# Expert-output stores from another queue, two of five combines of layer 0 from another engine, and an earlier attention output

## The edit

The attention output O of a unit is issued one step after its transposes T instead of two (`OUT_LEAD` 5 becomes `LEAD + 1`, 4), on PE, VectorE and in the plan of the PSUM banks. The store of each expert's output is issued by GpSimd, between its loads of expert rows, instead of by ScalarE. In layer 0 the combine of tiles 3 and 4 leaves PE: ScalarE multiplies the first expert's rows by their gate, and VectorE multiplies the second's by theirs and adds. The banks of the other combines become fixed.

```diff
-OUT_LEAD = 5
-    for step in range(len(UNITS) + OUT_LEAD):
+    for step in range(len(UNITS) + LEAD + 1):
...
-    if 0 <= step - OUT_LEAD < len(UNITS) and output_after(step - OUT_LEAD):
-        out.append(("O", step - OUT_LEAD))
+    if 0 <= step - LEAD - 1 < len(UNITS) and output_after(step - LEAD - 1):
+        out.append(("O", step - LEAD - 1))
...
-COMBINE_AT = [6, 2, 4, 6, 2]
+COMBINE_AT = [4, 0, 2, 4, 0]
...
@@ GpSimd, the experts of a layer
+                        def store(e, b):
+                            wait(pool, ys_out[b], base * 8 + (e - b) * 8)
+                            wait(pool, ys_low, base + e + 1 + CREDIT)
+                            wait(pool, ys_high, base + e + 1 + CREDIT)
+                            pool.dma_start(slots_out(e), ys[:, b, :]).then_inc(ys_out[b], 16)
                         for e in range(3):
                             load(e, e % 2)
                         with pool.Fori(0, NE // 2 - 2) as i:
                             load(2 * i + 3, 1)
+                            store(2 * i, 0)
                             load(2 * i + 4, 0)
+                            store(2 * i + 1, 1)
                         load(NE - 1, 1)
+                        for e in range(NE - 4, NE):
+                            store(e, e % 2)
@@ PE, combine and the end of a layer
-                    lo = combine_at(l, t)
+                    lo = COMBINE_AT[t] * BANK
...
                             first_columns(l + 1, turn + 1)
-                        for t in range(3, TT):
-                            combine(base, turn, t)
+                        else:
+                            for t in range(3, TT):
+                                combine(base, turn, t)
@@ ScalarE, output of an expert and the end of a layer
                     act.activation(ys[:, b, 512:1024], ps[:, lo + 512:lo + 1024], ACT.Copy).then_inc(ys_high, 1)
-                    act.wait_ge(ys_high, base + e + 1 + CREDIT)
-                    act.wait_ge(ys_low, base + e + 1 + CREDIT)
-                    act.dma_start(slots_out(e), ys[:, b, :]).then_inc(ys_out[b], 16)
...
+                        def weighted(t):
+                            act.wait_ge(yg_in[t], base * 2 + 32)
+                            act.activation(y_1st[t], y_1st[t], ACT.Copy, scale=gates[:, 0, t:t + 1]).then_inc(y_first, 1)
                         updated(0)
                         if l + 1 < DEPTH:
+                            weighted(3)
                             normalised(0)
+                            weighted(4)
                             first_columns(l + 1, turn + 2)
@@ VectorE, update(t): x of a tile
-                            lo = combine_at(l, t)
-                            dve.wait_ge(combine_full, turn * TT + (t + 1))
-                            V(y_t, ps[:, lo:lo + D], rows[:, 0, t // TL, :], ALU.mult).then_inc(combine_read, 1)
+                            lo = COMBINE_AT[t] * BANK
+                            if t < 3 or l + 1 == DEPTH:
+                                dve.wait_ge(combine_full, turn * TT + (t + 1))
+                                if l + 1 < DEPTH and t == 2:
+                                    dve.sem_inc(combine_full, TT - 3)
+                                V(y_t, ps[:, lo:lo + D], rows[:, 0, t // TL, :], ALU.mult).then_inc(combine_read, 1)
+                            else:
+                                dve.wait_ge(yg_in[t], base * 2 + 32)
+                                dve.wait_ge(y_first, turn * 2 + (t - 2))
+                                dve.scalar_tensor_tensor(out=y_t, in0=y_t, scalar=gates[:, 1, t:t + 1],
+                                                         in1=y_1st[t], op0=ALU.mult, op1=ALU.add).then_inc(y_chain, 1)
+                                dve.wait_ge(y_chain, turn * 2 + (t - 2))
+                                V(y_t, y_t, rows[:, 0, t // TL, :], ALU.mult).then_inc(combine_read, 1)
```

More of the change, by code:

```diff
@@ L491, in mixer_kernel @@
         combine_full = sem("combine_full")
+        y_first = sem("y_first")
+        y_chain = sem("y_chain")
         combine_read = sem("combine_read")
@@ L532, in acquire @@
             return ps[:, b * BANK:(b + banks) * BANK]
-        def combine_at(l, t):
-            b = plan.where[l + 1, ("hT", 0)][1] if l + 1 < DEPTH else 0
-            return (b + COMBINE_AT[t]) % 8 * BANK
         def place(l, key):
@@ L1912, in _ @@
                             dve.reciprocal(rowinv[:, col], rowsum[:, col]).then_inc(inv_ready.sem, 1)
-                    if step >= OUT_LEAD and output_after(step - OUT_LEAD):
-                        key = output_after(step - OUT_LEAD)
+                    if step > LEAD and output_after(step - LEAD - 1):
+                        key = output_after(step - LEAD - 1)
                         kind, p, t = key
```

## What the kernel has to compute

```python
def layer(x):                                            # DEPTH = 2
    x = x + g1 * mixing(modulate(x, norm1, sh1, sc1))
    return x + g2 * moe_ffn(modulate(x, norm2, sh2, sc2))

def moe_ffn(h, w_router, b_router, w1, w3, w2):          # 16 experts, top 2 of one group
    s = jax.nn.sigmoid((h @ w_router).astype(jnp.float32))
    ...
    gates = jnp.sum(jax.nn.one_hot(idx, N_EXPERTS) * wsel[..., None], axis=-2)
    hid = jax.nn.silu(jnp.einsum('bnd,edf->bnef', h, w1)) * jnp.einsum('bnd,edf->bnef', h, w3)
    return jnp.einsum('bnef,efd->bnd', hid * gates[..., None], w2)

def sdpa(q, k, v):                                       # per head
    p = jax.nn.softmax(q @ k.T * scale)
    return p @ v
```

## Where the time went without the edit

| | before |
|---|---|
| time, median of 3 runs | 1301.75 us (1301.2 to 1307.98) |
| the profiled execution: its time / its span | 1301.75 us / 1300.1 us |
| PE busy | 1135.0 us (87%) |
| DVE / ACT / POOL busy | 435.5 / 263.7 / 253.3 us |
| mean granted TensorE clock | 0.947 |
| chain that ended last | PE 83%, DVE 5%, DMA 5%, issue 3%, POOL 2%, ACT 1% |

### One profiled run, no edit

The page is one execution under the profiler, slowest core; times in us unless marked ns, Lnnn a source line. Parts: engine busy times, 40 slices in busy tenths (PEclk is TensorE's granted clock), DMA queues, the critical chain, the costliest instruction groups (busy, mean ns, idle before and its releaser), DMA issues.

```text
span 1300.1 us, 13017 instructions
## 1 busy us (share of the span) xinstructions
PE 1135.0 (87%) x4234; PEld 590.6 (45%) x4234; DVE 435.5 (34%) x1038; ACT 263.7 (20%) x607; POOL 253.3 (19%) x340
## 2 busy tenths in 40 slices
PE   4999999998994299999599999999999519999965
PEld 0455655554441144444245565555544204444422
DVE  0222112773234033333241112257523413333325
ACT  0321111453010111111041102134601011111111
POOL 1551000530113200000255200044102230000012
PEclk9899999999996599999899999999999759999998
DMA  9959112883007679999755912066300556999945
GB/s 352 312 158 361 35 49 77 311 303 135 0 1 265 244 293 368 366 361 355 266 203 146 376 62 75 33 241 262 97 17 1 226 209 258 355 370 379 353 142 210
DMA packets 61394, 280.37 MB, mean 216 GB/s; under 512 B 9264, under 2 KB 10416, under 8 KB 45472
## 3 DMA queue, kind: packets, MB, share of 16 engines
q1 hardware_dynamic: 31904, 185.63, 38.6%
q0 software_dynamic: 23248, 76.90, 17.5%
q10 hardware_dynamic: 6192, 17.20, 3.3%
HBM read 230.88 MB, written 51.21 MB: 217 GB/s over the span
## 4 chain that ended last, share of the span: by engine, by line
PE 83%; DVE 5%; DMA 5%; issue 3%; POOL 2%; ACT 1%; SPq 0%; POOLq 0%; ACTq 0%; DVEq 0%; PEldq 0%
PE ps L1303 17%; PE ps L1226 11%; PE ps L947 11%; PE ps L1322 9%; PE ps L1010 4%; PE ps L1003 3%; PE ps L948 3%; PE ps L1173 2%; PE ps L1203 2%; PE ps L1292 2%; PE ps L1334 2%; PE ps L1183 2%; PE ps L956 2%; DMA arena<-in_w_ada 2%; DMA expert_in<-arena,pos_i 1%
## 5 line engine op out<-in xcount | busy, mean ns | idle before, releaser
L1303 PE MATMUL ps<-arena 128*128 128x512 f32 x512 | 230.0, 603 | 3.5 <-DVE arena L2029 3.5
L947 PE MATMUL ps<-arena 128*128 128x512 f32 x320 | 163.8, 593 | 0.0
L1303 PEld LDWEIGHTS ps<-arena 128*128 128x128 f32 x512 | 98.7, 194 | 128.2 <-issue 123.4
L1226 PE MATMUL ps<-arena 128*128 128x512 f32 x320 | 138.8, 593 | 2.3 <-DVE arena L1919 2.3
L1322 PE MATMUL ps<-arena 128*128 128x512 f32 x256 | 115.5, 594 | 4.6 <-issue 4.6
L2029 DVE COPY arena<-ps 128x512 f32<-128x512 f32 x32 | 22.1, 691 | 262.2 <-PE ps L1292 262.2
L948 PEld LDWEIGHTS ps<-arena 128*128 128x128 f32 x320 | 60.8, 190 | 76.5 <-issue 76.5
L1226 PEld LDWEIGHTS ps<-arena 128*128 128x128 f32 x320 | 60.2, 190 | 76.7 <-issue 76.7
L1292 PE MATMUL ps<-arena 128*128 128x128 f32 x256 | 35.0, 282 | 49.3 <-DMA arena<-expert_in 49.3
L904 POOL DMA_DIRECT2D arena<-expert_in x32 | 17.1, 533 | 308.0 <-PE ps L1292 288.2
L1322 PEld LDWEIGHTS ps<-arena 128*128 128x128 f32 x256 | 46.1, 190 | 51.3 <-issue 51.3
(11 more groups left out here) (266 smaller groups left out, 1439.5 us busy)
## 6 DMA issues: line engine op xcount, KB each, us to landing
arena<-in_w SPq DMA_DIRECT2D x96, 1024.0 KB, 9.1
arena<-in_w_ada SPq DMA_DIRECT2D x48, 1024.0 KB, 6.8
expert_in<-arena POOLq DMA_DIRECT2D x2, 8192.0 KB, 27.2
arena<-expert_in POOLq DMA_DIRECT2D x32, 512.0 KB, 9.1
expert_out<-arena ACTq DMA_DIRECT2D x32, 512.0 KB, 8.0
arena<-in_w_t SPq DMA_DIRECT2D x10, 1024.0 KB, 12.4
arena<-in_w_out SPq DMA_DIRECT2D x8, 1024.0 KB, 5.9
arena<-mod_rows POOLq DMA_DIRECT2D x16, 512.0 KB, 8.3
```

The lines of the kernel that those rows point to most:

```text
L947: mm(out[:, 0:N_LAT], lhsT, rhs_of[:, 0:N_LAT], start=(k == 0), stop=(k == n - 1))
L1226: ins = mm(out[:, n * 512:(n + 1) * 512], yT[:, k, t * P:(t + 1) * P], w[k // 2][:, k % 2, n * 512:(n + 1) * 512], start=(k == 0), stop=(k ...
L1303: ins = mm(out, hsT[b][:, k, :], w[:, k, :], start=(k == 0), stop=(k == KD - 1))
```

## Measured

Run time went up by 1.4%.

The kernel became slower: 1322.51 us (median of 4, 1321.23 to 1323.62) against 1302.78 us for the kernel before (median of 4), a ratio of 1.014 with a 95% interval of 1.0118 to 1.0163. The profiled execution took 1322.96 us with a span of 1321.2 us, 21.1 us over the span before.

What follows compares the result with a forecast made beforehand. The prediction took the kernel as bound by PE, with the chain of waits leaving it for long only around the experts. Its terms, -3.7 + 3.2 - 0.8 + 0.5 = -0.8 us, gave about 1301 us, range 1295 to 1309.

Steps and rivals of the forecast that it cites:

- attention, put at +0.5 us in all: Attention: PE's wait for ScalarE's copies ahead of an output, 0.84 us in the last, may shrink or recur; +0.5 us.
- nothing would change inside the expert loop: Expert loop: loads issued some 5 us later still have two up projections of 7.2 us each before use; no change.
- The danger named as the strongest: Expert loop: stores and loads in line on one queue, rows 1 us late for 28 experts, 1329 us; slower 0.19 overall.
- ScalarE free earlier: Ahead of the last down projection: ScalarE issues no store before the last hidden copy; about -0.4 us, twice, -0.8.
- The last store: End of each layer: gathers wait for the store, slower on GpSimd's queue; +1.6 us, twice, +3.2.
- The combine off PE: Layer boundary: without combines of tiles 3 and 4, PE waits for VectorE's columns instead; about 3.7 us saved, not 6.9.
- the three places: Where the change acts on the chain of waits: the layer boundary, the last store of each layer, and attention.

## Review

### Why the prediction was wrong

- **What decided it.** The kernel is 1.4% slower because the attention output was moved one step nearer to its transposes, and there it waits for ScalarE's copy of them. PE's waits ahead of the outputs grew from 1.7 to 23.8 us, 20.7 of them in twenty waits that each ended 0.09 to 0.10 us after the end of such a copy, and attention takes 9.2 and 9.5 us more in the two layers. With the output moved in this way and nothing else changed, the kernel before took 1319.33 us instead of 1304.34 us; with only the output put back, the changed kernel took 1303.24 us. With the output still one step nearer, but ScalarE's copy moved ahead of its exponential, the changed kernel took 1306.55 us.
- **The step that failed: attention, put at +0.5 us in all.** It measured +18.7 us. The prediction read the one wait that the kernel before shows, 0.84 us ahead of the last output of a layer, allowed that it might recur at more places, and put a size on that without a reckoning. That wait lies where ScalarE has no exponentials left. The other outputs had no wait because a whole step lay in between, and that distance was the slack being removed. The Trainium skill, page "PSUM — Partial Sum Buffer", section "Engine vs sequencer instructions", says that ScalarE's queue is a strict FIFO; the trace agrees, as the copy began at 240.02 us, behind an exponential of 239.40 us, though its transposes had ended at 238.20 us.
- **Part of it could be read beforehand.** In the timeline of the kernel before, the transposes of one unit, those of the next, which an output needs, the exponential ahead of their copy, the third unit's transposes, behind which that output now stands, and the copy are these:

```profile
235.06 0.49 PE L1183 MATMUL ps<-arena 128*128 128x128 f32 x3
...
236.04 0.49 PE L1183 MATMUL ps<-arena 128*128 128x128 f32 x3
...
238.12 0.61 ACT L1525 ACTIVATE arena<-arena 128x384 f32<-128x384 f32 x1 [0.28 <-DVE arena L1897]
...
238.32 0.52 PE L1183 MATMUL ps<-arena 128*128 128x128 f32 x3
...
238.73 0.47 ACT L1548 ACTIVATE arena<-ps 128x384 f32<-128x384 f32 x1
```

  The copy ends at 239.20 us and the third transposes at 238.84 us. With the 0.10 us between copy and output, an output there would wait about 0.46 us. All 28 outputs read in this way give an estimate of 8.6 us, of which 1.7 us were there before: far more than +0.5 us, and under half of the 23.8 us measured.
- **The rest lies in the new order, which the old times do not hold.** In the changed kernel, the first of those transposes, an output that has moved up behind them, the exponential, and the output that waits are these:

```profile
235.73 0.49 PE L1192 MATMUL ps<-arena 128*128 128x128 f32 x3
...
236.15 0.88 PE L1212 MATMUL ps<-arena 128*64 128x128 f32 x12
...
239.40 0.61 ACT L1535 ACTIVATE arena<-arena 128x384 f32<-128x384 f32 x1 [0.90 <-DVE arena L1911]
...
240.59 0.88 PE L1212 MATMUL ps<-arena 128*64 128x128 f32 x12 [1.08 <-issue]
```

  The output at 236.15 us now stands ahead of the scores whose maximum the exponential needs. The exponential began 3.67 us after the first transposes (235.73 to 239.40 us), and 3.06 us after them in the kernel before (235.06 to 238.12 us); the wait became 1.08 us instead of the 0.46 us estimated. This was followed for one output; for the others it is not shown step by step.
- **That nothing would change inside the expert loop held.** The danger named as the strongest, loads and stores taking turns at 9.1 us each on one queue, did not come: a load now lands in 7.8 us, a store in 7.7, and PE's waits for expert rows are 49.1 us against 49.3. The prediction's price for that danger, rows 1 us late, did not follow from its own figures either, which are 3.8 us apart (18.2 against 14.4). The Trainium skill, page "DMA: Bandwidth & Descriptors", section "Issuing engines are not separate DMA queues", says that DMAs of all issuing engines run on the same 16 DMA engines and interleave; the trace is in line with it, as the loops took 380.81 us against 381.49. So the kernel became slower, as that warning said, but not by its mechanism.
- **ScalarE free earlier, put at -0.8 us, was too small.** PE's idle time ahead of the down projections fell from 4.6 to 3.1 us in the two layers. But the first up projections took 0.36 and 0.47 us longer, which was not followed, so the loops as a whole gained 0.68 us. That this is near 0.8 is luck.
- **The last store, put at +1.6 us in each layer, was too much.** It measured +0.92 and +0.60 us from the last down projection to the first combine. In layer 1 the transfer began 0.6 us later, near the 0.5 us put down for the issue. But the prediction took a load's 3.79 us for the landing, and the store landed in 2.89 us, against 2.64 us from ScalarE's queue.
- **The combine off PE, put at -3.7 us, was right in kind and lost two thirds.** The times behind that figure give 3.94 us (667.93 - 663.99). PE reached layer 1's projection 3.07 us sooner after the first combine, with the wait for VectorE's columns that the prediction expected, 3.55 us long. The first part of that projection then took 15.10 us instead of 13.33, as its first matmuls ran at a granted clock of 0.58 instead of 1.00. Net: -1.3 us.
- **Sum.** With the attention term at its measured size the prediction's 1301 us would have been 1301 - 0.5 + 18.7 = 1319 us, against 1322.5 measured. The other terms' errors come to +2.4 us (combine), -1.7 us (stores) and +0.1 us (loop), and 2.9 us lie outside the three places: 3.7 us, where 3.5 were left. With the output put back two steps behind, the rest of the change is worth nothing that can be told from zero (0.9989, 0.9977 to 1.0).

### What to carry to other kernels

The distance between two steps of a software pipeline has to cover the queue of every engine in between, not just the work: a copy that takes 0.47 us ended 2.3 us after its input was there, because the same engine does another unit's work first. Before shortening a distance, take each product in the trace, read when its consumer's input is really ready, and compare it with where the consumer would now stand; the absence of a wait in the old kernel says nothing. Then ask what the moved work now stands ahead of: here old times gave an estimate of 8.6 us, and 23.8 us were measured. Where a distance must be short, order the producing engine's step so that what is ready comes ahead of what still waits for another engine.

### What the runs showed of the hardware

A short hole in PE's work was paid for afterwards. The stage windows (columns: busy us of PE, PEld, DVE, ACT, POOL with instructions, granted TensorE clock as a share of full speed, DMA share, GB/s), before and after, at the start of layer 1's projection:

```profile
667.80:672.00 4.20, 4.20 (x12) 2.06 (x11) 2.45 (x2) 2.96 (x6) 0.96 (x3) 1.00 0.23 31
```

```profile
671.70:675.10 3.40, 0.00 (x0) 0.00 (x0) 3.37 (x7) 3.31 (x7) 0.50 (x2) 1.00 0.00 0
675.10:679.20 4.10, 4.01 (x6) 1.97 (x7) 4.03 (x4) 2.28 (x4) 3.46 (x3) 0.58 0.00 0
```

Before, PE was busy up to the projection and ran at full clock. After 3.55 us without work, in which it still stood at 1.00, the granted clock averaged 0.58 for the next 4.1 us, mostly the lower of its two levels (1.2 GHz of 2.4), and the first part of the projection lost 1.77 us. That stage took 15.10 or 15.11 us in all three profiled kernels with the combine off PE, and 13.33 us in both with it on PE. So taking work off the busiest engine, where PE then had to wait for another engine, gave back more than half of the 3.07 us saved.
